# A hybrid mixer block on eight cores: shift products on VectorE, earlier past work, and an output projection that begins with attention

**Trace summary.** How to read it: one execution, slowest core, us unless ns; L and a number is a source line. 1 busy time by engine, 2 the same in 40 slices (tenths; PEclk the granted TensorE clock), 3 DMA queues, 4 the chain that set the end, 5 groups by cost and what they waited for, 6 DMA issues and landing times.

```text
span 517.8 us, 8269 instructions; the slowest of 8 cores (515.3 to 517.8 us)
## 1 busy us (share of the span) xinstructions
PE 455.5 (88%) x3108; PEld 404.4 (78%) x3108; DVE 349.4 (67%) x599; ACT 272.1 (53%) x524; POOL 137.6 (27%) x75
## 2 busy tenths in 40 slices
PE   6599189899699899999678959899999999999993
PEld 4367168898588677876468848899999999999992
DVE  2766466754788988888653872676667667698533
ACT  1714474971575576574514554465666566544420
POOL 1044503000000000000210630355545554463432
PEclk9799589999799899999779989899999999999997
DMA  8974393361464566563840730455565566669902
GB/s 214 341 273 159 125 274 136 112 204 41 135 232 157 204 250 211 199 241 122 283 166 0 235 91 2 157 154 178 186 192 185 172 184 189 193 206 295 311 7 81
DMA packets 26215, 91.86 MB, mean 177 GB/s; under 512 B 3136, under 2 KB 4416, under 8 KB 26048
## 3 DMA queue, kind: packets, MB, share of 16 engines
q1 hardware_dynamic: 26176, 91.35, 54.5%
HBM read 90.29 MB, written 1.05 MB: 176 GB/s over the span
## 4 chain that ended last, share of the span: by engine, by line
PE 56%; DVE 24%; ACT 9%; issue 5%; DMA 3%; SPq 1%; POOL 1%; DVEq 0%; ACTq 0%; POOLq 0%
PE ps L497 35%; PE ps L754 9%; DVE stage L1104 6%; PE ps L481 3%; DMA KEPT_X<-xc 3%; DVE ring L1117 2%; DVE ring L1133 2%; PE ps L515 2%; PE ps L628 1%; DVE pFI L1280 1%; DVE WP L1125 1%; ACT ring L811 1%; PE ps L736 1%; ACT ring L788 1%; DVE SM L1315 1%
## 5 line engine op out<-in xcount | busy, mean ns | idle before, releaser
L406 POOL TENSOR_TENSOR ring<-stage,ring 128x1024 fp32r<-128x1024 f32 x36 | 104.0, 2889 | 303.0 <-ACT ring L788 302.6
L497 PE MATMUL ps<-H,ring 128*128 128x258 f32 (+2 forms) x1296 | 165.3, 290 | 7.7 <-DVE H L1450 4.1
L497 PEld LDWEIGHTS ps<-H,ring 128*128 128x128 f32 x1296 | 163.0, 192 | 9.6 <-issue 8.8
L481 PE MATMUL ps<-WP,ring 128*128 128x512 f32 x408 | 100.8, 404 | 3.2 <-DVE WP L1125 3.2
L788 ACT ACTIVATE ring<-stage 128x1024 fp32r<-128x1024 f32 x84 | 85.7, 1050 | 31.1 <-DMA stage<-wu 12.8
L481 PEld LDWEIGHTS ps<-WP,ring 128*128 128x128 f32 x408 | 77.7, 194 | 21.7 <-issue 5.0
L1117 DVE TENSOR_TENSOR ring<-stage,ring 128x1024 fp32r<-128x1024 f32 x48 | 64.5, 1344 | 19.8 <-ACT ring L788 15.7
L754 PE MATMUL ps<-HID,ring 128*128 128x256 f32 x528 | 64.2, 283 | 0.9 <-DVE HID L1478 0.5
L754 PEld LDWEIGHTS ps<-HID,ring 128*128 128x128 f32 x528 | 63.6, 192 | 1.5 <-DVE HID L1478 0.7
L1104 DVE SCALAR_TENSOR_TENSOR stage<-stage,CT 128x1024 f32<-128x1024 f32 x32 | 44.7, 1397 | 3.6 <-DMA stage<-wada 1.6
L1058 ACT ACTIVATE cv<-ps,PARS 128x256 f32<-128x256 f32 x44 | 24.2, 557 | 33.8 <-PE ps L497 33.8
(11 more groups left out here) (234 smaller groups left out, 580.5 us busy)
## 6 DMA issues: line engine op xcount, KB each, us to landing
stage<-wu SPq DMA_DIRECT2D x86, 512.0 KB, 4.8
stage<-wada SPq DMA_DIRECT2D x48, 512.0 KB, 5.0
stage<-xc SPq DMA_DIRECT2D x13, 512.0 KB, 4.7
stage<-xt SPq DMA_DIRECT2D x13, 512.0 KB, 4.8
W<-wfi SPq DMA_DIRECT2D x4, 512.0 KB, 16.4
KEPT_X<-xc SPq DMA_DIRECT2D x3, 512.0 KB, 10.5
XR<-xr SPq DMA_DIRECT2D x1, 1032.0 KB, 10.1
out<-M SPq DMA_DIRECT2D x4, 256.0 KB, 2.4
```

The source lines that it names most:

```text
L406: pool.tensor_tensor(lo, raw(it), hi.bitcast(fp32), ALU.subtract).then_inc(s["lo_p"], 1)
L481: ins = mm(ps[:, bank(it), :], x[:, a, k, :], WP[:, z, k, :], start=(k == 0 and not a and not z), stop=(k == KD - 1 and z == 1))
L497: ins = mm(ps[:, bank(it), 0:n], w[:, a, k, :], rhs(z, k), start=(k == 0 and not a and not z), stop=(k == KD - 1 and z == 1))
```

**Timings so far.**

| what | value |
|---|---|
| median of 3 runs | 521.35 us (520.88 to 553.82) |
| profiled execution, its own time | 520.32 us |
| its span (slowest core; all cores 515.3 to 517.8) | 517.8 us |
| busy: TensorE / VectorE / ScalarE / GpSimd | 455.5 / 349.4 / 272.1 / 137.6 us |
| chain that ended last: TensorE / VectorE / ScalarE | 56% / 24% / 9% |

**Computes.**

```python
mod = c_act @ w_ada + b_ada                       # 6 x 1024 values
sh1, sc1, gt1, sh2, sc2, gt2 = split(mod, 6)
h = rms_norm(x, g_pre_mix) * (1 + sc1) + sh1
hq, hf, hi, hgate, pv, aq, ak, av = split(h @ w_in)
o_a = hgrn2_mixer(hq, hf, hi, hgate, lb, hg_norm)  # gated linear recurrence over all earlier tokens
o_b = pool_mixer(pv, pool_w, pool_scale)           # causal averages over 2, 4, 8, 16 tokens
o_c = sink_swa_attention(aq, ak, av, sinks)        # window of 128
mix = concat([o_a, o_b, o_c]) @ w_out
x = x + gt1 * rms_norm(mix, g_post_mix)
h = rms_norm(x, g_pre_ffn) * (1 + sc2) + sh2
y = conv_ffn(h, w_up, conv_w, conv_b, w_down)      # d_ff 2816
x = x + gt2 * rms_norm(y, g_post_ffn)
```

**Change tried.** All eight shift blocks are now multiplied and summed on VectorE; two of them were multiplied on GpSimd and summed on ScalarE. The order of the first loads, of ScalarE's first halves and of VectorE's first low halves differs. The first past gate (`past_take(0)`, `past_softplus(0)`, `past_logs(0)`) and four modulation blocks are done among the input units and no longer in the slots. On TensorE, the first three output units do their four attention k-steps ahead of the state products of the recurrence.

```diff
-SHIFT_ON_POOL = (1, 3)
-ADA_SLOTS = (1, 1, 1, 1, 2, 2, 2, 2, 2, 2, 2, 2, 2, 2)
+ADA_EARLY = 4
+ADA_SLOTS = (1, 1, 1, 1, 1, 2, 2, 2, 1, 2, 2, 1, 2, 1)
...
-ORDER = [("ada", 8), ("ada", 9), ("f", 0), ("m", 0), ("m", 1), ("ada", 10), ("ada", 11), ("m", 2), ("m", 3), ("f", 1),
+ORDER = [("ada", 8), ("ada", 9), ("m", 0), ("m", 1), ("f", 0), ("m", 2), ("m", 3), ("ada", 10), ("ada", 11), ("f", 1),
...
-ORDER += [("w", 2), ("w", 3), ("c", 0)] + [("w", u) for u in range(4, U_OUT)] + [("x", KEPT), ("x", KEPT + 1)]
+ORDER += [("w", 2), ("w", 3), ("c", 0)] + [("w", u) for u in range(4, U_OUT)] + [("ada", i) for i in ADA_LATER[:2]] + [("x", KEPT)]
+ORDER += [("ada", i) for i in ADA_LATER[2:ADA_EARLY]] + [("x", KEPT + 1)]
...
 # GpSimd
-            pool.wait_ge(s["ct_ready"], 1)
-            modulated(SHIFT_ON_POOL[0])
             low(0)
-            modulated(SHIFT_ON_POOL[1])
             low(1)
 # TensorE
             mm(ps[:, 6, 0:EXT], PW[:, 1, :], PV[:, 1, ext], start=True, stop=True).then_inc(s["pool_mm"], 1)
+            pe.wait_ge(s["att_ready"], 2 * NC)
+            for o in range(PV_BANK + 1):
+                unit(U_OUT + o, mixed, EXT, ks=range(4))
             pe.wait_ge(s["intra_mm"], 1)
             pe.wait_ge(s["qe_ready"], 1)
             for n in range(NC):
...
-            pe.wait_ge(s["att_ready"], 2 * NC)
             pe.wait_ge(s["mix_ready"], 2)
             for o in range(EARLY):
-                unit(U_OUT + o, mixed, EXT, ks=range(KD - 2))
+                unit(U_OUT + o, mixed, EXT, ks=range(4 if o <= PV_BANK else 0, KD - 2))
 # ScalarE
             high_kept(0)
+            high_kept(1)
             fi_high(0)
-            for p in range(1, KEPT):
-                high_kept(p)
+            high_kept(2)
+            high_kept(3)
             fi_high(1)
+            fi_high(2)
             act.wait_ge(s["stat_mm"], 1)
             inv_rms(ps[:, 5, 0:KWIN], KWIN, D, RB[:], "rb_ready")
-            fi_high(2)
             fi_high(3)
...
-            summed(0)
-            h_high(0)
             high(0)
-            summed(1)
-            h_high(1)
             act.wait_ge(s["xn_ready"], KEPT)
             high(1)
+            h_high(0)
+            h_high(1)
             h_high(2)
...
             evac(U_GATE, GT[:, 0, ext], "g_evac")
             high_piece(KEPT)
+            past_softplus(0)
...
-                if 0 <= i < PAST:
+                if 1 <= i < PAST:
                     past_softplus(i)
 # VectorE
-                if g < 2:
-                    low_kept(2 * g)
+                if g == 0:
+                    low_kept(0)
                 split_fi(g)
-                if g < 2:
-                    low_kept(2 * g + 1)
+                if g == 0:
+                    for p in range(1, KEPT):
+                        low_kept(p)
...
                 for i in ADA_SHIFT[two]:
-                    if i in SHIFT_ON_POOL:
-                        dve.wait_ge(s["mod_a"], SHIFT_ON_POOL.index(i) + 1)
-                    else:
-                        modulation(i, in_psum)
+                    modulation(i, in_psum)
...
             low(4)
             low(5)
+            past_take(0)
...
             low(10)
             low(11)
+            for i in ADA_LATER[:2]:
+                modulation(i)
             low_piece(KEPT)
+            for i in ADA_LATER[2:ADA_EARLY]:
+                modulation(i)
             dve.wait_ge(s["g_exp"], 1)
             step(tt(GT[:], GT[:], tmp[:, 0:2, 0:MAIN], ALU.mult))
+            past_logs(0)
...
-                if 0 <= i < PAST:
+                if 1 <= i < PAST:
                     past_take(i)
...
-                if 0 <= i < PAST:
+                if 1 <= i < PAST:
                     past_logs(i)
```

More of the change, by code:

```diff
@@ L70 @@
 ADA_LATER, ADA_LAST = list(range(2 * KD, 5 * KD)), list(range(5 * KD, 6 * KD))
-SHIFT_ON_POOL = (1, 3)
-ADA_SLOTS = (1, 1, 1, 1, 2, 2, 2, 2, 2, 2, 2, 2, 2, 2)
-assert sum(ADA_SLOTS) == len(ADA_LATER)
+ADA_EARLY = 4
+ADA_SLOTS = (1, 1, 1, 1, 1, 2, 2, 2, 1, 2, 2, 1, 2, 1)
+assert ADA_EARLY + sum(ADA_SLOTS) == len(ADA_LATER)
 GATE_AFTER = {u: ADA_LAST[(u - U_DOWN - 4) // 2] if (u - U_DOWN - 4) // 2 < KD else None for u in range(U_DOWN + 4, UNITS)}
-ada_of_slot = lambda i: ADA_LATER[sum(ADA_SLOTS[:i]):sum(ADA_SLOTS[:i + 1])] if i < len(ADA_SLOTS) else []
-ORDER = [("ada", 8), ("ada", 9), ("f", 0), ("m", 0), ("m", 1), ("ada", 10), ("ada", 11), ("m", 2), ("m", 3), ("f", 1),
+ada_of_slot = lambda i: ADA_LATER[ADA_EARLY + sum(ADA_SLOTS[:i]):ADA_EARLY + sum(ADA_SLOTS[:i + 1])]
+ORDER = [("ada", 8), ("ada", 9), ("m", 0), ("m", 1), ("f", 0), ("m", 2), ("m", 3), ("ada", 10), ("ada", 11), ("f", 1),
          ("ada", 12), ("ada", 13), ("f", 2), ("ada", 14), ("ada", 15), ("f", 3), ("ada", 0), ("ada", 1), ("w", 0),
          ("ada", 2), ("ada", 3), ("w", 1), ("ada", 4), ("ada", 5), ("ada", 6), ("ada", 7)]
-ORDER += [("w", 2), ("w", 3), ("c", 0)] + [("w", u) for u in range(4, U_OUT)] + [("x", KEPT), ("x", KEPT + 1)]
+ORDER += [("w", 2), ("w", 3), ("c", 0)] + [("w", u) for u in range(4, U_OUT)] + [("ada", i) for i in ADA_LATER[:2]] + [("x", KEPT)]
+ORDER += [("ada", i) for i in ADA_LATER[2:ADA_EARLY]] + [("x", KEPT + 1)]
 for _i in range(PAST):
@@ L272, in hymba_core @@
         names += [f"fi_loaded{i}" for i in range(4)] + [f"kept{i}" for i in range(KEPT)]
-        names += """c_exp c_rep c_mm ct_ready mod_done mod_p mod_a ab_ready sh_ready sh_rep consts zr_zero aq_zero fi_hi fi_lo bias_mm bias_ready hi_x hi_w lo_x lo_y lo_v lo_p split_done
+        names += """c_exp c_rep c_mm ct_ready mod_done ab_ready sh_ready sh_rep consts zr_zero aq_zero fi_hi fi_lo bias_mm bias_ready hi_x hi_w lo_x lo_y lo_v lo_p split_done
           sq_done r_done act_steps dve_steps pool_steps sq_x stat_mm rb_ready r_mm xn_ready h_hi h_ready
@@ L408, in low @@
                 pool.sem_inc(*freed(it))
[L410 to L413, removed]
             pool.wait_ge(s["rb_ready"], 1)
@@ L625, in _ @@
             pe.wait_ge(s["sh_rep"], 1)
-            pe.wait_ge(s["mod_done"], 2 * KD - len(SHIFT_ON_POOL))
+            pe.wait_ge(s["mod_done"], 2 * KD)
             for k in range(KD):
@@ L699, in _, with mixed @@
             mm(ps[:, 6, 0:EXT], PW[:, 1, :], PV[:, 1, ext], start=True, stop=True).then_inc(s["pool_mm"], 1)
+            def mixed(z, k):
+                k = MIX_ORDER[k]
+                return MIXB[:, z, k, :] if k < 4 else MIXA[:, z, k - 4, :]
+            pe.wait_ge(s["att_ready"], 2 * NC)
+            for o in range(PV_BANK + 1):
+                unit(U_OUT + o, mixed, EXT, ks=range(4))
             pe.wait_ge(s["intra_mm"], 1)
@@ L707, in _ @@
             ins.then_inc(s["o_mm"], 1)
-            def mixed(z, k):
-                k = MIX_ORDER[k]
-                return MIXB[:, z, k, :] if k < 4 else MIXA[:, z, k - 4, :]
             def summed_last(of, acc, bank_, n):
@@ L817, in fi_high @@
                     act.activation(WP[:, 0, k, :], W32[:, k, :], ACT.Copy, scale=AB[:, 0, 0, k:k + 1]).then_inc(s["fi_hi"], 1)
[L819 to L825, removed]
             def h_high(g):
@@ L862, in _, with past_softplus @@
                 high(u)
+            def past_softplus(i):
+                act.wait_ge(s["pfi"], i + 1)
+                if i:
+                    act.wait_ge(s["plog"], i)
+                step(act.activation(pT[:], pFI[:, i % 3, 0:256], ACT.Abs))
+                step(act.activation(pT[:], pT[:], ACT.Exp, scale=-1.0))
+                act.activation(pT[:], pT[:], ACT.Ln, bias=ones[:, 0:1]).then_inc(s["psp"], 1)
             def evac(u, dst, signal):
@@ L969, in past_keys @@
                     .then_inc(s["pkd"], 1)
[L971 to L977, removed]
             for i in range(SLOTS):
@@ L1178, in _, with past_take, past_logs @@
             h_low(KD // 2 - 1)
+            def past_take(i):
+                it = ("x", MAINP + i)
+                mm_done(dve, it)
+                if i:
+                    dve.wait_ge(s["r_done"], MAINP + i)
+                if i >= 3:
+                    dve.wait_ge(s["past_mm"], i - 2)
+                stt(pFI[:, i % 3, :], ps[:, bank(it), :], rsp[:, MAINP + i:MAINP + i + 1], bias_fi[:], ALU.mult, ALU.add)\
+                    .then_inc(s["pfi"], 1)
+                dve.wait_ge(s["pfi"], i + 1)
+                dve.sem_inc(*taken(it))
+            def past_logs(i):
+                z = pFI[:, i % 3, 0:256]
+                dve.wait_ge(s["psp"], i + 1)
+                if i >= 3:
+                    dve.wait_ge(s["pb_mm"], i - 1)
+                stt(pL[:, i % 3, :], z, 0.0, pT[:], ALU.min, ALU.subtract).then_inc(s["plog"], 1)
             V_.tensor_copy(SHB[:], AB[:, 0, 1, :].unsqueeze(2).to_broadcast([P, KD, P])).then_inc(s["sh_rep"], 1)
@@ L1271, in _ @@
             dve.sem_inc(s["kdt_ready"], 1)
[L1273 to L1290, removed]
             def past_exponent(i):
```

**Effect.** Change in run time: -4.2%.

The changed kernel takes 500.15 us (median of 4 runs, 498.64 to 537.3) against 521.56 us (median of 4), a ratio of 0.9581 with a 95% interval of 0.9536 to 0.9625. The profiled execution took 501.67 us; its slowest core has a span of 499.0 us. The ratios leave out executions in which a group of cores was granted a lower clock than the others, which the medians hold. The forecast was 502 us (494 to 511).

A forecast was written before the change was run, and what follows sets the result against it. The prediction saw three limits: a VectorE, GpSimd and ScalarE relay preparing h, chains and VectorE work in the slots, and TensorE waits in the output projection. 521.35 - 11 - 5 - 3 = 502 us, between 494 and 511.

The forecast's parts named there:

- eight products in a row, 17 us from the first, h ready at 63 us where it is 72: Preparation of h: all shift products on VectorE, with h splits between, end h at 63 us; stage total 11 us.
- the shifts start some 3 us earlier: Preparation of h: reordered loads and third f/i weight split, done before GpSimd normalises x, start the shifts about 3 us sooner.
- The 1 us that the sum gave back for such collisions: Preparation of h: allowance of 1 us for VectorE colliding with GpSimd's weight splits, within the stage's 11 us.
- The gain passes on whole: Behind the preparation of h: TensorE is nearly always busy, so the stage's 11 us should reach the end undiminished.
- First past gate: 2 us: Slots: 0.74 us on VectorE, then about 1.4 us on ScalarE, leave a chain TensorE waits 4.32 us for; 2 us.
- Three of the four slots that lose a block are bound by VectorE, one by TensorE: 3 us: Slots: four modulation blocks of about 1.35 us move to earlier VectorE idle time; three slots VectorE-bound, so 3 us.
- Output projection: 3 us: Output projection: attention part of three units fills TensorE's idle time around the stretched state products; 3 us.
- The way to the other side: Last shift loads wait for staging buffers and VectorE becomes late for TensorE: 525 us; slower by over 2% given 0.02.

**Why the prediction was right.**

**The main cause.** The kernel went from 521.56 to 500.15 us (ratio 0.9581, interval 0.9536 to 0.9625) because three stages whose length was set by chains over VectorE, ScalarE and GpSimd became shorter, one after the other, and nearly all of it reached the end. The largest part is the first stage: made alone on the kernel before, it took the time from 521.53 to 512.82 us. It removed a wait of 8.59 us of VectorE for a shift block that GpSimd multiplied and ScalarE summed. For the rest I compare spans, each the median over the cores whose mean granted clock was 0.925 or more. Putting the four modulation blocks back into the slots cost 5.9 us, putting the first past gate back 3.6 us, and putting the output projection back 3.3 us; with 8.75 to 9.1 us for the first stage that makes 21.6 to 21.9 us. The whole is 20.6 to 22.0 us, depending on the session from which the kernel before is taken, so the parts are known to about a microsecond.

**The total.** The forecast of 502 us was a sum of 11, 5 and 3 us for the first stage, the slots and the output projection. Measured were about 9, 9.5 and 3.3 us by undoing parts, and 7.2, 8.1 and 5.3 us between events of the traces (the block that left the last slot falls into the third of these stretches). That the total came within 2 us is luck: a first term that was too large and a second that was too small cancelled.

**First stage, "eight products in a row, 17 us from the first, h ready at 63 us where it is 72".** Right in mechanism: from the first shift product to the last low half of h it took 17.8 us where it had taken 25.5 (medians over the cores). The 72 us from which the step counted were those of one core, and the median was 69.8; in the changed kernel it is 60.8. With only the products moved to VectorE and the old orders the span was 497.9 us, against 504.65 with the whole stage put back and 495.5 in the changed kernel: 6.8 us from the products, 2.4 from the orders.

**First stage, "the shifts start some 3 us earlier" through the reordered starts and third split, failed.** They began 1.4 us earlier, and the orders had no part in it: with the old orders and the products moved, the last split ahead of the shifts ended at 42.8 us, in the changed kernel at 43.0, before at 44.4. What went away was GpSimd's first shift product, beside which a VectorE instruction of 128 x 2 elements had taken 2.31 us. The step took the cost of the third split of the f/i weights (5.09 us beside GpSimd's work, 1.42 us clear of it) as saved by doing it earlier. But GpSimd's normalising of x stayed where it was, and the fourth split, 1.41 us before, met the last of it and GpSimd's first weight split right behind, and took 4.83 us. The 1 us that the sum gave back for such collisions was too little. The Trainium skill's page "SBUF — State Buffer", in "Who interferes with whom", says that a VectorE instruction with two SBUF inputs and a GpSimd instruction that reads SBUF exclude one another for a whole instruction; the trace agrees, since the split, which reads W and WP from SBUF, and even an addition of 2 elements per partition (2.38 us) are held up, while the shift product that ran beside GpSimd's next split, with one input in SBUF and one in PSUM, took its 1.21 us. What the orders did give lies behind that point: with the old ones GpSimd split the first weight block only at 52.91 us (on the profiled core) and so kept its staging buffer from the loads, and the stretch from the first shift product to the last low half of h was 20.7 us instead of 17.8.

**"The gain passes on whole" failed by 1.8 us.** h was ready 9.0 us earlier (median over cores), slot 0 began 7.2 us earlier. Seven of eight cores were granted a clock of 0.50 for 3.4 us in the input units, behind a wait of TensorE of 1.9 to 2.0 us, and took 53.4 us instead of 51.9 from the bias product to the first slot; the eighth kept 1.00 and took 52.0. The kernel before has the same wait on all eight cores and no fall. In the profiled executions of all six kernels with the new shift products 22 of 48 cores had the fall (the changed kernel's with 7 of 8 had the most), in the two with the old ones 1 of 16. So it comes more often with the change, but these 1.5 us are in part the chance of this one execution, and what decides it stays open.

**"First past gate: 2 us" was too small: 3.5 us.** The step counted the gate's own instructions. Behind the softplus in ScalarE's program stood the high half of the next piece (1.05 us), which had to wait for a gate it has nothing to do with, and VectorE waited for that half; 0.4 us of logs went too. The stretch from the first chunk-state product to the second past gate fell from 10.04 to 6.53 us on every core, and it is 10.04 us again with the gate alone put back. TensorE's wait for the first level fell from 4.32 to 0.84 us.

**"Three of the four slots that lose a block are bound by VectorE, one by TensorE: 3 us" was wrong in the one, and in its sum.** Three blocks of 1.35 us are 4 us by the step's own figures. TensorE was busy for 37.8 of the 39.8 us from slot 5 to slot 9 of the kernel before, which I read as its being the limit. But slot 8 became 1.98 us shorter on the profiled core when its block left, and 1.38 us, the block's own time, on four other cores, while eight of the nine other slots that kept their blocks stayed equal to 0.02 us. On those four cores VectorE had no wait above 0.3 us in the slot. The further 0.6 us were a wait of 0.7 us for ScalarE, which was late because TensorE was, on exactly those cores that had been granted 0.50 for 3.4 us some 20 us earlier (11 of the 24 cores of the three profiled kernels that have the block there, and none of the other 13); so by the rows TensorE counts there only where its clock had fallen. With the blocks put back the kernel took 505.98 us and the slot 12.16 us again, on four cores, and 11.54 on the others.

**"Output projection: 3 us" held.** The state products ran 2.34 us without a wait, where they had stretched to 3.17 us with 1.42 us of waiting on either side, and put back, the order cost 3.3 us of span (4.1 us between the events). What the step didn't name is the clock: on the profiled core the first output products had run at a granted clock of 0.50 (267 to 272 us); in the changed kernel they run at 0.95 (243 to 248 us), and the stretch at 0.50 lies ahead of them (236 to 243 us). With the order put back, the first twelve of these products took 2.92 us at the lower clock, and the twelve of a later unit 1.60.

**The way to the other side** (loads of the last shift blocks too late for their staging buffers, 525 us) didn't happen: the longest wait for such a load was 0.58 us on the profiled core and 0.95 us on any. With the old orders it did appear, at 0.94 and 1.55 us on the profiled core.

**What to carry to other kernels.**

Walk an engine's program, not its busy share: slots in which TensorE was busy for 95% of the time were still set by VectorE's sequence, and what showed it was an interval between equal events in which VectorE had hardly any idle time. When an instruction leaves a chain, count what stood behind it in the same engine's program as well, since an in-order engine held that back too. When work is moved away from a collision, look at what moves into its place: unless the other engine's work moved too, the next instruction pays. And compare such intervals on all cores: a difference that only some of them show belongs to what sets these apart, here a clock that had fallen 20 us earlier.

**What the runs showed of the hardware.**

With the first stage put back alone the kernel took 523.15 us instead of the 508 or so that the other runs add up to, since in each of its 11 executions one or more pairs of neighbouring cores were slower. In the profiled one, cores 2 and 3 had spans of 520.6 and 520.9 us at a mean granted clock of 0.90, the other six 502.0 to 509.2 us. Core 2 fell to 0.81 of full speed at about 101 us and was still there at 250 us, while core 0 had a mean of 0.98 from 104 to 250 us; 0.81 is neither the full 2.4 GHz nor the 1.2 GHz that 0.50 stands for. The page "TensorE: Matmul & The Clock Gate" of the Trainium skill, in "Seeing it yourself", tells of a current limit that takes a die to 13/16 of the clock when three of its cores run dense products. 13/16 is 0.8125, and the level agrees; the extent does not, as here two cores had it and their two neighbours on the same die had not, and the measurement decides. A single pair at a mean of 0.89 to 0.91 was also seen in 3 of the 13 executions of the kernel before on that chip (527 to 529 us), and in one or two of the four or five executions of three of the other variants, but in none of the changed kernel's. Whether the old first stage together with the new slots makes it come every time, or these 11 executions were unlucky, stays open: it wasn't tried on another chip. The practical lesson is that a time that is the slowest core's must be read beside the clocks of all cores before it is taken for the price of a change.
